# Moving one sample's value sum from the first FFN to the prompt's attention

## The diff under test

The first FFN sums the values of samples 0 to 4 alone. Weights of samples 5 and 6 go to DRAM. In `attention` a ring of 12 pages in the residual's place serves the value sums of samples 5 and 6, one quad to a step in steps 1 to 16 and 21 to 32 and four quads behind; GpSimd issues all their loads. Bank 7 is theirs, and the prompt's output uses bank 6 alone. The last sample's scores stay in SBUF (at 24 KB of the residual's place), so the copy to DRAM and back is gone. In `ssm` its weights are made during the transposes at the beginning, and all its 16 quads stand before the transposes of the states.

```diff
-    WEIGHED_HERE = 6
+    WEIGHED_HERE = 5
...
-    VR = 16
-    BANKS = (6, 7)
+    VR = 12
...
     def weigh(self, pe, n):
         b, quad = divmod(n, 16)
         if n == 0:
-            pe.wait_ge(self.weights_in, 16)
-        if n == 16:
-            pe.wait_ge(self.last.done, 1)
+            if self.last:
+                pe.wait_ge(self.last.done, 1)
+            else:
+                pe.wait_ge(self.weights_in, 16 * self.count)
+        elif quad == 0:
+            pe.wait_ge(self.stored, b)
...
@@ attention
+        QUADS_IN = {i: (i - 1,) for i in range(1, 17)} | {i: (i - 5,) for i in range(21, 33)} | {33: (28, 29), 34: (30, 31)}
+        OWN_AT, COLUMNS_AT, STORE_AT = 17, 19, 19
...
-                sp.dma_start(self.z_dram, self.last.z[:, :]).then_inc(self.z_kept, 16)
+                vals.load_pages(sp)
+                vals.load_weights(sp)
...
+                pool.wait_ge(vals.pages_in, 16)
+                vals.load(pool, range(Values.VR))
+                vals.prepare(pool)
+                vals.load(pool, range(Values.VR, vals.count * 64))
...
-                    act.activation(self.oT[:, j, half * HALF:(half + 1) * HALF], ps[6 + half], ACT.Copy).then_inc(S["out_sb"], 1)
+                    act.activation(self.oT[:, j, half * HALF:(half + 1) * HALF], ps[6], ACT.Copy).then_inc(S["out_sb"], 1)
 
                 for i in range(STEPS + 4):
+                    if i >= 4 and (i - 4) % 4 == 3:
+                        out(i - 4)
...
-                    if i >= 4 and (i - 4) % 4 == 3:
-                        out(i - 4)
+                    if i == STORE_AT:
+                        vals.store(act, 0)
+                vals.store(act, 1)
...
-                    if j and qb % 4 == 0:
-                        pe.wait_ge(S["out_sb"], 2 * (j - 1) + qb // 4 + 1)
+                    if s and qb % 4 == 0:
+                        pe.wait_ge(S["out_sb"], s // 4)
...
                     if i >= 3:
                         values(i - 3)
+                    for n in QUADS_IN.get(i, ()):
+                        vals.weigh(pe, n)
+                    if i == COLUMNS_AT:
+                        vals.columns(pe, 0)
+                vals.columns(pe, 1)
...
@@ ssm
+                last.prepare(pool)
                 pool.memset(Us[:, :, :], 0.0).then_inc(q["cleared"], 1)
+                pool.wait_ge(late_v.pages_in, 16)
+                late_v.load(pool, range(Values.VR))
                 pool.memset(toep[:, :, :], 0.0).then_inc(q["cleared"], 1)
                 late_v.prepare(pool)
-                late_v.load(pool, 0, late_v.OTHERS)
+                late_v.load(pool, range(Values.VR, 64))
...
+                last.act(act)
                 for i in range(11):
                     n = min(3, G - 3 * i)
+                    if i == 10:
+                        last.weights(act)
...
-                act.wait_ge(q["v"], self.ssm_states)
-                last.act(act)
...
                 for i in range(11):
+                    if i == 3:
+                        last.page_sums(pe)
+                    if i == 7:
+                        last.within_page(pe)
...
-                weigh(14)
+                for n in range(16):
+                    late_v.weigh(pe, n)
...
-                last.page_sums(pe)
-                weigh(1)
-                last.within_page(pe)
-                weigh(1)
+                late_v.columns(pe, 0)
...
-                        weigh(2)
-                for b in range(Values.COUNT):
-                    late_v.columns(pe, b)
```

More of the change, by code:

```diff
@@ L749, in __init__ @@
         self.kt = at("last_kt", [P, self.KR, self.KC * 512], 0)
-        self.z = at("last_z", [P, 512], 16)
+        self.z = at("last_z", [P, 512], 24)
         self.keys = k.a["cache_k"].rearrange("g p n -> p g n")
@@ L800, in load_bias @@
         sp.dma_start(self.bias[:, :], self.k.a["sb_bias"].rearrange("(a n) -> a n", a=1).to_broadcast([P, NS])).then_inc(self.tables_in, 16)
-    def load_scores(self, sp):
-        sp.dma_start(self.z[:, :], self.k.z_dram).then_inc(self.tables_in, 16)
     def prepare(self, pool):
@@ L812, in dve @@
         view = lambda t: t[:, :].rearrange("p (g h) -> p g h", h=NS)
-        v.wait_ge(self.tables_in, 32)
+        v.wait_ge(self.tables_in, 16)
         v.scalar_tensor_tensor(out=view(self.zb), in0=view(self.z), scalar=0.125,
@@ L841, in act, with weights @@
         act.activation(self.e[:, :], self.e[:, :], ACT.Ln, bias=1.0).then_inc(self.kept, 1)
+    def weights(self, act):
         act.wait_ge(self.logw, 2)
@@ L855, with __init__ @@
 class Values:
-    VR = 16
-    FIRST = Timetable.WEIGHED_HERE
-    COUNT = NS - FIRST
-    BANKS = (6, 7)
-    def __init__(self, k, vt, w, own, mask, pages, last):
-        self.last = last
-        self.k, self.vt, self.w, self.own, self.mask, self.pages = k, vt, w, own, mask, pages
+    VR = 12
+    def __init__(self, k, name, first, count, bank, vt, w, own, mask, pages, last=None):
+        self.k, self.first, self.count, self.bank, self.last = k, first, count, bank, last
+        self.vt, self.w, self.own, self.mask, self.pages = vt, w, own, mask, pages
         self.values = k.a["cache_v"].rearrange("g p n -> p g n")
         self.pages_in, self.weights_in, self.consts, self.v_used, self.own_done, self.columns_done, self.stored = (
-            k.sem(f"late_v_{s}") for s in ("pages_in", "weights_in", "consts", "used", "own_done", "columns", "stored"))
-        self.v_in = [k.sem(f"late_v_in{r}") for r in range(self.VR)]
+            k.sem(f"{name}_{s}") for s in ("pages_in", "weights_in", "consts", "used", "own_done", "columns", "stored"))
+        self.v_in = [k.sem(f"{name}_in{r}") for r in range(self.VR)]
     def load_pages(self, sp):
-        sp.dma_start(self.pages[:, :], self.k.a["page_table"][self.FIRST:NS].rearrange("b g -> (b g)").rearrange("(a n) -> a n", a=1)).then_inc(self.pages_in, 16)
+        sp.dma_start(self.pages[:, :], self.k.a["page_table"][self.first:self.first + self.count].rearrange("b g -> (b g)").rearrange("(a n) -> a n", a=1)).then_inc(self.pages_in, 16)
     def load_weights(self, sp):
[L875 to L879, removed]
+        for b in range(self.count):
+            sp.dma_start(self.w[:, b], self.k.ws_dram[self.first + b - Timetable.WEIGHED_HERE]).then_inc(self.weights_in, 16)
     def prepare(self, pool):
[L882 to L885, removed]
         pool.memset(self.mask[:, :], 1.0).then_inc(self.consts, 1)
@@ L894, in prepare, with load @@
                                pattern=[[-1, 512]], channel_multiplier=64).then_inc(self.consts, 1)
-    def load(self, eng, parity, pages):
-        for n in pages[parity::2]:
+    def load(self, eng, pages):
+        for n in pages:
             if n >= self.VR:
@@ L912, in weigh @@
             pe.wait_ge(self.v_in[p % self.VR], (p // self.VR + 1) * 16)
-            i = pe.matmul(self.k.ps[self.BANKS[b]][32 * c:32 * c + 32, :], self.w[:, b, quad * 32:(quad + 1) * 32],
+            i = pe.matmul(self.k.ps[self.bank][32 * c:32 * c + 32, :], self.w[:, b, quad * 32:(quad + 1) * 32],
                           self.vt[:, p % self.VR], start=quad == 0, stop=quad == 15)
@@ L917, in own_heads @@
     def own_heads(self, v, b):
-        v.wait_ge(self.consts, 9)
+        if b == 0:
+            v.wait_ge(self.consts, 9)
+        else:
+            v.wait_ge(self.columns_done, b)
         v.wait_ge(self.v_used, (b + 1) * 16)
-        v.tensor_tensor(self.own[:, b], self.k.ps[self.BANKS[b]], self.mask[:, :], ALU.mult).then_inc(self.own_done, 1)
+        v.tensor_tensor(self.own[:, :], self.k.ps[self.bank], self.mask[:, :], ALU.mult).then_inc(self.own_done, 1)
     def columns(self, pe, b):
@@ L924, in columns @@
         for j in range(4):
-            i = pe.matmul(self.k.ps[self.BANKS[b]][:, j:j + 1], self.own[:, b, j * P:(j + 1) * P], self.k.ones[:, 0:1],
+            i = pe.matmul(self.k.ps[self.bank][:, j:j + 1], self.own[:, j * P:(j + 1) * P], self.k.ones[:, 0:1],
                           start=True, stop=True)
@@ L930, in store @@
         act.wait_ge(self.columns_done, b + 1)
-        act.activation(self.k.osT[:, :, self.FIRST + b:self.FIRST + b + 1],
-                       self.k.ps[self.BANKS[b]][:, 0:4].rearrange("p (k a) -> p k a", a=1), ACT.Copy).then_inc(self.stored, 1)
+        act.activation(self.k.osT[:, :, self.first + b:self.first + b + 1],
+                       self.k.ps[self.bank][:, 0:4].rearrange("p (k a) -> p k a", a=1), ACT.Copy).then_inc(self.stored, 1)
 class Kernel:
@@ L984, in persistent @@
         self.x_dram = scratch("x_scratch", [P, KD * NT])
-        self.z_dram = scratch("z_scratch", [P, 512])
-        self.z_kept = self.sem("z_kept")
         self.x_away, self.x_back = self.sem("x_away"), self.sem("x_back")
@@ L2189, in attention @@
         MASKED = -1e30
+        in_x = lambda name, shape, kb: nc.alloc_sbuf_tensor_at(name, shape, F32, offset=self.x_offset + kb * 1024)
```

(30 more changed lines are left out.)

## What the kernel has to compute

```python
def half_ffn(x, g, w_gate, w_up, w_down):
    h = rmsnorm(x, g)
    return x + 0.5 * ((jax.nn.silu(h @ w_gate) * (h @ w_up)) @ w_down)

def sb_weights(z, q_pos, k_pos):
    mask = k_pos[None, :] < q_pos[:, None]
    log_keep = jnp.where(mask, jax.nn.log_sigmoid(-z), 0.0)
    after = lax.cumsum(log_keep, axis=z.ndim - 1, reverse=True) - log_keep
    return jnp.where(mask, jnp.exp(jax.nn.log_sigmoid(z) + after), 0.0)

# sample: z = q . k_past * scale + bias;  w = sb_weights(z);  o = w . v_past
# k_past, v_past = cache_k[page_table], cache_v[page_table]
# layer: x = half_ffn(x); q, k, v, u = split(rmsnorm(x) @ w_in)
#        mixed = [rmsnorm(attention(q, k, v)), rmsnorm(s5_mix(u))]; x += mixed @ w_out
#        x += cross_attend(...); x = half_ffn(x)
```

## Where the time went without the edit

| what | value |
|---|---|
| median of three runs | 3013.39 us |
| the profiled execution: its span | 3018.0 us |
| PE busy | 2743.8 us (91%) |
| DVE busy | 1732.8 us (57%) |
| ACT busy | 908.3 us (30%) |
| POOL busy | 598.7 us (20%) |
| read from HBM, written | 453.22 MB, 22.62 MB |

### Its profile

The page is one execution under the profiler, slowest core; times in us unless marked ns, Lnnn a source line. Parts: engine busy times, 40 slices in busy tenths (PEclk is TensorE's granted clock), DMA queues, the critical chain, the costliest instruction groups (busy, mean ns, idle before and its releaser), DMA issues. The chain is left out here.

```text
span 3018.0 us, 44859 instructions
## 1 busy us (share of the span) xinstructions
PE 2743.8 (91%) x15387; PEld 2215.2 (73%) x15387; DVE 1732.8 (57%) x2290; ACT 908.3 (30%) x1701; POOL 598.7 (20%) x845
## 2 busy tenths in 40 slices
PE   6778899999999999988869789978999999999997
PEld 4456666666666677865526789954989999999997
DVE  7549999898898937777452554382252222222226
ACT  4221211221111114049613633131053333332334
POOL 1010032222222301200211000050013322222223
PEclk8779999999999999999878899999999999999999
DMA  9866699989898825511296531053011111111111
GB/s 359 302 219 195 194 323 315 315 309 312 313 301 293 302 87 177 166 56 29 102 276 207 175 98 36 22 196 126 29 50 43 42 43 54 42 42 48 42 42 57
DMA packets 334117, 478.20 MB, mean 158 GB/s; under 512 B 26600, under 2 KB 215397, under 8 KB 332110
## 3 DMA queue, kind: packets, MB, share of 16 engines
q1 hardware_dynamic: 291110, 333.29, 33.3%
q0 software_dynamic: 42416, 142.32, 13.9%
q10 hardware_dynamic: 408, 0.31, 0.0%
HBM read 453.22 MB, written 22.62 MB: 158 GB/s over the span
## 5 line engine op out<-in xcount | busy, mean ns | idle before, releaser
L88 DVE TENSOR_TENSOR wlo<-raw,whi 128x1024 fp32r<-128x1024 f32 (+1 forms) x184 | 220.9, 1210 | 409.4 <-ACT whi L84 409.3
L1957 POOL TENSOR_TENSOR xT<-xT,ffn_down 128x344 f32<-128x344 f32 x264 | 249.2, 946 | 714.3 <-ACT ffn_down L2001 710.0
L111 PE MATMUL banks<-ffn_ghi,whi 128*128 128x344 f32 (+1 forms) x880 | 323.4, 367 | 66.1 <-DVE ffn_glo L1749 31.0
L84 ACT ACTIVATE whi<-raw 128x1024 fp32r<-128x1024 f32 (+1 forms) x184 | 189.1, 1040 | 544.9 <-PE banks L113 413.3
L111 PE MATMUL banks<-ffn_hhi,whi 128*128 128x344 f32 x1056 | 339.3, 321 | 8.2 <-DVE ffn_hlo L141 5.4
L609 POOL DMA_DIRECT2D ffn_vt<-in_cache_v_dram x384 | 206.0, 537 | 683.5 <-issue 681.0
L112 PE MATMUL banks<-ffn_hlo,whi 128*128 128x344 f32 x1056 | 338.0, 320 | 0.0
L113 PE MATMUL banks<-ffn_hhi,wlo 128*128 128x344 f32 x1056 | 337.9, 320 | 0.0
L113 PE MATMUL banks<-ffn_ghi,wlo 128*128 128x344 f32 (+1 forms) x880 | 316.0, 359 | 0.0
L112 PE MATMUL banks<-ffn_glo,whi 128*128 128x344 f32 (+1 forms) x880 | 315.3, 358 | 0.0
L111 PE MATMUL banks<-a_hhi,whi 128*128 128x512 f32 x704 | 288.3, 410 | 12.8 <-DVE wlo L88 12.8
(11 more groups left out here) (475 smaller groups left out, 4911.5 us busy)
## 6 DMA issues: line engine op xcount, KB each, us to landing
ffn_kt<-in_cache_k_dram SPq DMA_DIRECT2D x448, 256.0 KB, 4.4
ffn_vt<-in_cache_v_dram POOLq DMA_DIRECT2D x384, 256.0 KB, 4.9
raw<-in_w_ffn_gate_dram SPq DMA_DIRECT2D x44, 512.0 KB, 4.0
raw<-in_w_ffn_up_dram SPq DMA_DIRECT2D x44, 512.0 KB, 4.1
raw<-in_w_ffn_down_dram SPq DMA_DIRECT2D x44, 512.0 KB, 4.7
last_kt<-in_cache_k_dram POOLq DMA_DIRECT2D x64, 256.0 KB, 3.1
s_vt<-in_cache_v_dram POOLq DMA_DIRECT2D x64, 256.0 KB, 5.4
s_vt<-in_cache_v_dram SPq DMA_DIRECT2D x64, 256.0 KB, 5.2
```

What stands on the lines that cost most here:

```text
L84: act.activation(self.k.whi[c % W_RING][:, 0:self.width], self.slots[s][:, 0:self.width], ACT.Copy).then_inc(self.hi_done, 1)
L88: dve.tensor_tensor(self.k.wlo[c % W_RING][:, 0:self.width], self.slots[self.slot(n, c)][:, 0:self.width], self.k.whi[c % W_RING][:, 0:sel ...
L111: pe.matmul(out, whi, rhi, start=first, stop=False)
L1957: pool.tensor_tensor(x, x, dt_[:, m % DR, 0:n], ALU.add).then_inc(added, 1)
```

## On the chip

New time over old: 1.0133, so slower.

The changed kernel takes 3051.49 us (median of four runs, 3045.22 to 3059.46), the kernel before 3010.99 us (four runs, 2995.3 to 3025.14; seven later ones have a median of 3011.71). The ratio is 1.0133, 95% interval 1.0099 to 1.0167: about 40 us slower.

A forecast was written before the change was run, and what follows sets the result against it. TensorE was taken to bound part of the first FFN and, after the change, the attention. Terms: -13 us (first FFN) + 16 (attention) - 19 (state-space stage) = -16 us, so 2997 us, range 2975 to 3018.

The forecast's parts named there:

- The first pages and the single output bank bring short waits: Attention: one reason, beside idle time not all usable, for adding 16 us; the waits got no size of their own.
- a lump of 16 us: Attention: time added for the 32 quads, idle time not all usable, first pages and the single output bank together.
- The 32 quads: Attention: at 0.96 to 1.18 us each, 31 to 38 us of TensorE against 24 us idle; the stage turns TensorE-bound.
- Its DMA is idle (0.10), so 128 pages fit beside it: Attention, 164 us long: DMA busy share 0.10, so the page loads for the value sums fit in the stage.
- The state-space stage: Scan ends as before, the work behind it goes, 6 us are given back: 19 us off.
- 8 + 17 = 25 us: Behind the scan: some 8 us waiting for the last sample's weights with its matmuls, and 18 quads, 17 us, go.
- the 6 us given back: State-space stage: 6 us lost to weights made in the transposes ahead of the scan and waits on ScalarE and clock.
- since 52 pages beyond the ring still go through: State-space stage: reason given that the scan ends there as before, with 52 pages still loaded beside it.
- The first FFN: First FFN: 16 quads are 19 us of TensorE, about ten where VectorE would soon limit; 13 us off.
- The rival named in the forecast: Every quad hits a TensorE-ScalarE handshake: attention +45 us, FFN -8, state-space -19, total 3031 us; slower had chance 0.17.
- 18 quads for one sample: Last sample's value matmuls: 144 records counted as 18 quads, costing 21.29 us.
- The price of 1.18 us a quad: TensorE cost per quad from the last sample's value matmuls, used for the FFN saving and the attention's upper bound.

## Looking back

### Why the prediction was wrong

The forecast was 2997 us, 16 us below the 3013 it started from; the kernel became about 40 us slower. **The main cause is the prompt's attention: it went from 168.2 to 222.0 us, +53.8 us, where the forecast added 16.** It has three parts: the single output bank (18.4 us), the value sums' own work (21.1 us) and their page loads (14.3 us). Runs that added the change's parts one after the other split it:

| attention stage | us | added |
|---|---|---|
| before: two output banks, no value sums | 168.2 | |
| one output bank, copy at the end of the iteration, no value sums | 179.1 | +10.9 |
| the same with the copy at the start | 186.6 | +7.5 |
| with all 32 quads of matmuls, their column sums and stores, but only the first 12 pages loaded | 207.7 | +21.1 |
| with all 128 pages: the changed kernel | 222.0 | +14.3 |

Each stage is that of one trace, and the order of the steps matters for their sizes: with all value sums in, moving the copy back to the end of the iteration made the stage 6 us longer (228.2), not shorter.

- **"The first pages and the single output bank bring short waits" was the step that failed most.** The bank was part of a lump of 16 us and costs 18.4 us alone. Before, the output had one bank for each half of the queries, so a bank was used again eight steps after its last start. With one bank TensorE may not start the next four steps' sums until ScalarE has copied the last. Both work through fixed queues, so one waits for the other whichever way the copy is placed: TensorE 11.4 us in four waits with the late copy, ScalarE 19.5 us in eight with the early one. VectorE, fed by ScalarE, waits too. With the waits comes a lower clock, which the forecast did not have in this stage: without any value sums the same matmuls kept TensorE busy for 154.3 us at a granted clock of 0.91 with the early copy, against 141.6 us at 0.97 before. How much of the 18.4 us that makes is open.
- **The 32 quads: the forecast was 31 to 38 us of TensorE against 24 us in which it idles.** With their column sums and stores they cost 21.1 us of time. A quad takes 1.06 us beside the steps. In the middle of the stage four quads, 4.3 us of matmuls, add 1.4 us to four steps: 1.2 us go into idle time, and 1.7 us come back, as the clock was 1.00 in these steps, where it was 0.92 without the quads. The forecast compared sums of busy time; it did not ask what each quad stands in front of. 8.6 us fall on the stage's ends: the first quads stand where the pipeline fills, the last four and the column sums behind it. Another 4.3 us fall on the one stretch of four steps in which sample 5's column sums and their store stand. TensorE was never full: 172 us of 195.
- **"Its DMA is idle (0.10), so 128 pages fit beside it" missed who issues them.** The transfers did fit: between the first output copy and the last the loads cost nothing (162.0 us with them, 162.4 with only twelve). The loads cost 14.3 us all the same. 9.6 us are GpSimd making a mask between page 12 and page 13: with the mask made after page 64 the stage took 212.4 us. The remaining 5 us fall behind the last output copy, where TensorE takes the last pages as GpSimd issues them, one per 1.16 us.
- **The state-space stage gave 7 us, not 19.** Two parts were right: behind the scan 8 + 17 = 25 us were forecast to go and 27.5 went, and the 6 us given back, above all for the last sample's weights ahead of the scan, came: the states were ready 88.0 us after the stage's first copy of s_U, against 82.0 us in the kernel before. The failed step was that the values would end with the scan "since 52 pages beyond the ring still go through". Before, the states waited 9.1 us for TensorE to finish its value sums; now, ready at 1612.2, they waited 23.7 us, 14.6 more. The pages were issued by GpSimd alone: 52 x 1.16 = 60 us, where the scan takes 42. With the loads split over two queues again the 16 quads took 54.7 us instead of 66.2, and the states waited 12.2 us, so the single queue makes 11.5 of the 14.6 us. The other 3 us (two more quads ahead of the states, a ring of 12 pages instead of 16) are not taken apart. The Trainium skill, page "Perfetto Trace Analysis", section "DMA Optimizations", says that spreading DMAs over several issuing engines may help where making the descriptors is the limit, and describes the issuing engine as then looking busy. The shorter 54.7 us agree with the first; GpSimd's row does not look so, with 28 us busy of 66.
- **The first FFN was right:** 13 us forecast, 15.6 measured at the start of the attention (1302.2 against 1317.8 us, the one trace of before). Over the seven traces with the same changed FFN that start lies between 1293.6 and 1311.1 us, 1303.4 in the mean. VectorE took over as the limit while keys are scored, with 39.73 of 40 us.
- **The rival named in the forecast** (attention +45 us, total 3031 us) had the right stage and came nearest in its size, but put it all on the quads, which are 21 of the 54 us; and its total is 20 us short, since it too took 19 us off the state-space stage.
- **One reading was off without effect:** the forecast counts 18 quads for one sample; its rows are of a window that takes in two quads more than the sample's 16. The price of 1.18 us a quad stays.

The stretches add up to 28.6 us, the difference of the two traces; the medians are 40.5 us apart. The 12 us between the two are not assigned: they are within the spread of single runs, 30 us for the kernel before and 14 us for the changed one.

### What to carry to other kernels

Work moved into a stage "beside" other work needs three things counted there, not one: idle time of the engine, the resources that the stage gives up for it (here one of two PSUM banks for the output, 18 us in a stage of 168), and the pace of the queue that feeds it (1.16 us a page from GpSimd against the DMA engines' room). In a pipeline of engines that hand work round in a fixed order, a sum of busy times does not tell the cost; ask for every inserted piece what stands behind it in the same queue, at the start and the end of the stage above all. Look at the granted clock beside the waits: a new wait that leaves TensorE with little to do can come with slower matmuls behind it (here 154 us of busy time for what took 142), and added matmuls can give some of that back. Preparations that aren't needed yet, such as a mask, belong behind the loads that are.

### What the runs showed of the hardware that was not expected

- Added waits of 2 to 3 us in a pipeline between engines went with falls of TensorE's clock, several times in the stage; in the kernel before, without them, it was 1.00 from the first output copy to the last. With one output bank, the early copy and no value sums, TensorE was busy 0.65 us of the 2 us from 1364 to 1366, and from 1368 to 1372 the granted clock was 0.57 on average; over the whole stage it was 0.91, against 0.97 before, and with the 32 quads in the same steps it was 0.95.
- GpSimd issues loads of 256 KB one per 1.15 to 1.16 us while it has many to issue, though each shows only 0.54 us; the first few of a series go out in 0.54 us each. Timeline of GpSimd in the state-space stage of the changed kernel:

```profile
1527.00 1.62 POOL L891 DMA_DIRECT2D s_vt<-in_cache_v_dram  x3
1528.90 0.55 POOL L891 DMA_DIRECT2D s_vt<-in_cache_v_dram  x1 [0.28 <-issue]
1530.05 0.54 POOL L891 DMA_DIRECT2D s_vt<-in_cache_v_dram  x1 [0.61 <-issue]
```

- GpSimd's selects on the mask (32x512) take 602 to 611 ns while VectorE rests, and 603 to 1685 ns in the attention beside VectorE's scans and products; 2484 ns was the longest with the mask made later. The Trainium skill, page "SBUF — State Buffer", section "SBUF: two separate sides", says that a GpSimd operation that reads SBUF and a VectorE operation with two SBUF inputs lock each other out for a whole instruction; the longer selects agree with that, though no run takes VectorE's work away.
- With the loads over two queues TensorE's clock stayed at a mean of 0.53 for 76 us, near the lower of its two levels (1.2 GHz), although it was busy 75.34 us of them; it had been busy 39.42 of the 55 us before, with gaps for pages. In the changed kernel it had been busy 55.51 of 66 us before the same matmuls, and these ran at 0.90. It cost 26 us. That the two queues bring this about is not shown: the run was made once, and the clock also fell in the run without value sums in the attention and with the late copy, whose loads in this stage are those of the changed kernel. There TensorE had been just as busy before as in the changed kernel (55.19 of 66 us against 55.51, both at 0.97), and the clock was 0.66 for the next 20 us against 1.00; the stretch to s_gT took 55.7 us instead of 49.8. Windows of that run:

```profile
1528.00:1594.00 66.00, 55.19 (x128) 7.90 (x120) 40.83 (x29) 0.00 (x0) 28.13 (x52) 0.97 0.71 207
1594.00:1614.00 20.00, 19.65 (x77) 14.71 (x76) 6.51 (x14) 11.61 (x25) 0.00 (x0) 0.66 0.03 9
```
